# Attention stage of a hybrid encoder block: accumulator banks by turns, fill products in another order

## The diff under test

Products and weighted sums in banks 6 and 7 take the two banks by turns. The list of fill products is ordered anew; the number of products is the same, and each unit's share is now precomputed (tile 4 has its own). The V loads of the next tile are queued at the fourth unit of a tile instead of the second. For four units, the pads of the weight buffer are cleared by VectorE instead of GpSimd, at another place in the list. In the first stage, the key product of the meta and halo chunk has 288 columns instead of 384, and the copy and the store behind it are cut alike.

```diff
...
 PARTS = 'BACE'
 CELLS = {'B': (3, 4), 'A': (1, 2, 0), 'C': (5, 6, 7)}
 SBANK = {'B': 0, 'A': 2, 'C': 4}
-XBANK, YBANK, PBANK = 0, 6, 7
+XBANK = 0
 EDGE = 6 * 256
 PTW = EDGE + 256
...
     zg = lambda c, a=0, b=8: [('z', c, g) for g in range(a, b)]
     qg = lambda c: [('q', c, fc) for fc in range(KC)]
-    fill = {0: zg(0, 0, 6) + qg(1) + zg(0, 6), 1: zg(1, 0, 4) + qg(2) + zg(1, 4, 6), 2: zg(1, 6) + zg(2, 0, 2) + qg(3) + zg(2, 2, 4),
-            3: zg(2, 4) + zg(NCH, 0, 2) + zg(3, 0, 4), 4: zg(3, 4, 6) + qg(4) + zg(3, 6)}
-    for t in range(5, 12):
-        fill[t] = zg(t - 1, 0, 4) + qg(t) + zg(t - 1, 4, 6)
-    fill[12] = zg(10, 6) + zg(11) + zg(9, 6)
+    fill = {0: zg(0, 0, 6) + qg(1) + zg(0, 6), 1: zg(1, 0, 6) + qg(2) + zg(1, 6), 2: zg(2, 0, 4) + qg(3) + zg(2, 4, 6),
+            3: zg(2, 6) + zg(NCH, 0, 2) + zg(3, 0, 6), 4: zg(3, 6) + qg(4), 5: zg(4, 0, 6) + qg(5) + zg(5, 0, 2)}
+    for t in range(6, 12):
+        fill[t] = zg(t - 1, 2, 6) + qg(t) + zg(t, 0, 2)
+    fill[12] = zg(10, 6) + zg(11, 2) + zg(9, 6)
     fill[13] = [f for c in (8, 7, 6, 5, 4) for f in zg(c, 6)]
-    return fill
+    share = {t: [len(fill[t]) * (fc + 1) // 8 - len(fill[t]) * fc // 8 for fc in range(KC)] for t in fill}
+    share[4] = [2, 2, 2, 1, 1, 1, 1, 0]
+    out = []
+    for t in range(NTL):
+        for n in share[t]:
+            out.append([fill[t].pop(0) for _ in range(n)])
+        assert not fill[t]
+    return out
 def second_stage(sg, bk):
     work = []
-    st = dict(us=0, qb=0)
+    st = dict(us=0, acc=0)
     k_free = {}
     k_seen = set()
     q_of = {}
...
         work.append(('mult', u, part, made))
         sg.mark('p_ready', ('p', u, part))
-    def weighted(u, par, bank=PBANK):
-        bk.take(('pv', u, par), (bank,))
+    def acc_bank():
+        st['acc'] = 1 - st['acc']
+        return 6 + st['acc']
+
+    def weighted(u, par):
+        bk.take(('pv', u, par), (acc_bank(),))
         work.append(('pv', u, par))
         sg.mark('product_done', ('pv', u, par))
...
     work.append(('htm',))
     sg.mark('hm_in', ('htm',), 16)
     for fc in range(KC):
-        product(('q', 0, fc), YBANK + fc % 2)
+        product(('q', 0, fc), 6 + fc % 2)
         evict(('q', 0, fc))
     for G in range(2):
-        meta(0, G, YBANK + G)
+        meta(0, G, 6 + G)
     fill = fill_of()
     left = None
...
             cb = u // 6
             work.append(('convert', cb, ('exp', u - 1, 'B')))
             sg.mark('gate_weight_cast%d' % (cb % 2) if cb < 8 else 'out_weight_cast%d' % (cb % 2), ('w3', cb), 16)
-        if t in (4, 13) and fc < 2:
-            work.append(('rezero', u))
-            sg.mark('p_zeroed', ('rz', u))
-        n = len(fill[t])
-        mine = fill[t][n * fc // 8:n * (fc + 1) // 8]
+        mine = fill[u]
         scores(u)
         exponentials(u, 'B')
         if left:
             evict(left)
+        if t in (4, 13) and fc < 2:
+            work.append(('rezero', u))
+            sg.mark('p_pads_zeroed', ('rz', u))
         weights(u, 'B')
         if u > 0:
             weighted(u - 1, 0)
...
             product(mine[0], XBANK)
             evict(mine[0])
         elif mine:
-            product(mine[0], YBANK)
+            product(mine[0], acc_bank())
             evict(mine[0])
         if u > 0:
             weighted(u - 1, 1)
...
             meta(t + 1, 1, 3)
         if len(mine) == 2:
             left = mine[1]
-            product(left, YBANK)
+            product(left, acc_bank())
         for job in plan.get(u, []):
             job[0](*job[1:])
         if fc == 0 and t + 1 < NTL:
             for i in TILES[t + 1]['ch']:
                 k_need(i)
-        if fc == 1:
+        if fc == 3:
             v_need(t + 1)
         if t == NTL - 1 and fc == 1:
             weights3((0, 1, 2, 3, 4, 5, 9, 10, 11), work, sg)
...
         evict(left)
     weighted(len(UNITS) - 1, 0)
     norm(len(UNITS) - 1, 0)
-    weighted(len(UNITS) - 1, 1, YBANK)
+    weighted(len(UNITS) - 1, 1)
     norm(len(UNITS) - 1, 1)
     return work
...
             else:
                 copy(dst[:, 0:4], src(4))
                 copy(dst[:, 4:8], src(4))
-                copy(KMs[:, fc, :], ps[:, 256:384]).then_inc(at['ev', 'K', ci, fc][0], 1)
+                copy(KMs[:, fc, 0:32], ps[:, 256:288]).then_inc(at['ev', 'K', ci, fc][0], 1)
         def evict_values(q, copy, w):
             _, ci, j, cg, by, hs, vs = w
...
                     mm.then_inc(at['T', n][0], 1)
                 elif w[0] == 'K':
                     _, ci, fc, by, hs = w
-                    N = 512 if ci < NCH else 384
+                    N = 512 if ci < NCH else 288
                     b = bk.bank['K', ci, fc]
                     pe.wait_ge(*at['ev', 'T', tiles.index((ci, 3 if ci < NCH else 2))])
                     pe.wait_ge(*at['w', fc // 2])
...
                     dve.wait_ge(*at[made])
                     dve.wait_ge(*at['exp', u, part])
                     dve.eng.tensor_tensor(out=p, in0=p, in1=e, op=ALU.mult).then_inc(at['p', u, part][0], 1)
+                elif w[0] == 'rezero':
+                    u = w[1]
+                    dve.wait_ge(*at['pv', u - 2, 1])
+                    cells = PT[u % 2][:, :, 0:EDGE].rearrange('p a (c x) -> p a c x', c=6)
+                    dve.eng.memset(cells[:, :, :, 64:96], 0.0)
+                    dve.eng.memset(cells[:, :, :, 192:256], 0.0)
+                    dve.eng.memset(PT[u % 2][:, :, EDGE + 64:EDGE + 128], 0.0).then_inc(at['rz', u][0], 1)
                 elif w[0] == 'norm':
                     _, u, par = w
                     t, fc = UNITS[u]
...
                     pool.eng.memset(PT[0][:], 0.0).then_inc(at['pt0',][0], 1)
                     pool.wait_ge(*at['kT', NCH - 2])
                     pool.eng.memset(PT[1][:], 0.0).then_inc(at['pt0',][0], 1)
-                elif w[0] == 'rezero':
-                    u = w[1]
-                    pool.wait_ge(*at['pv', u - 2, 1])
-                    cells = PT[u % 2][:, :, 0:EDGE].rearrange('p a (c x) -> p a c x', c=6)
-                    pool.eng.memset(cells[:, :, :, 64:96], 0.0)
-                    pool.eng.memset(cells[:, :, :, 192:256], 0.0)
-                    pool.eng.memset(PT[u % 2][:, :, EDGE + 64:EDGE + 128], 0.0).then_inc(at['rz', u][0], 1)
                 elif w[0] == 'convert':
                     _, cb, gate = w
                     pool.wait_ge(*at[gate])
...
                         pool.wait_ge(*at['ev', 'K', ci, fc])
                     pool.eng.dma_start(out=kT_d[ci], in_=KTs[hs][:]).then_inc(at['kT', ci][0], 16)
                     if ci == NCH:
-                        pool.eng.dma_start(out=km_d, in_=KMs[:]).then_inc(at['km',][0], 16)
+                        pool.eng.dma_start(out=km_d[:, :, 0:32], in_=KMs[:, :, 0:32]).then_inc(at['km',][0], 16)
                 elif w[0] == 'vstore':
                     _, t, vs, ci, j = w
                     vr = VP0 + t * 128 if t < TA else (VS0 + (t - TA) * 128 if ci < NCH else VM)
```

## The computation

```python
def mixer_layer(x, norm_g, w_in, w_pool, pool_scale, rpb, meta_bias, w_out):
    h = rms_norm(x, norm_g)
    u, g_pool, q, k, v, g_na = jnp.split(h @ w_in, splits, axis=-1)      # six parts of 1024
    pool_out = pool_mixer(u, w_pool, pool_scale) * jax.nn.silu(g_pool)   # centred means, windows 2/4/8/16
    na_out = neighborhood_attention(q, k, v, rpb, meta_bias) * jax.nn.silu(g_na)
    return x + jnp.concatenate([pool_out, na_out], axis=-1) @ w_out
# attention: 16 heads of 64; tokens on a grid 64 wide; each query sees 8 rows x 16 columns of keys
# around it, with a relative bias, and 16 meta tokens; softmax over both. The end is rms_norm(x, final_g).
```

## The kernel as it stood

| | before |
|---|---|
| time, median of 3 runs | 1733.08 us (1731.13 to 1737.3) |
| profiled execution: its own time, its span | 1731.68 us, 1730.1 us |
| spans of the 8 cores | 1708.7 to 1730.1 us |
| TensorE matmul busy | 1650.5 us (95%) |
| VectorE, ScalarE, GpSimd busy | 960.3, 734.0, 154.8 us |
| granted TensorE clock, mean of the slowest core | 0.988 |

### Profiler output for the unedited kernel

One profiled execution on the slowest core, in us unless ns is written; L12 is line 12 of the kernel. 1 busy time (PEld: TensorE's weight loads), 2 busy tenths in 40 slices (PEclk: granted clock), 3 DMA queues, 4 the chain that ended last, 5 costly groups with the idle time before them and its releaser, 6 DMA issues.

```text
span 1730.1 us, 39490 instructions; the slowest of 8 cores (1708.7 to 1730.1 us)
## 1 busy us (share of the span) xinstructions
PE 1650.5 (95%) x14632; PEld 850.6 (49%) x14632; DVE 960.3 (56%) x1985; ACT 734.0 (42%) x1259; POOL 154.8 (9%) x262
## 2 busy tenths in 40 slices
PE   7999999999997989999999979999999999999998
PEld 3444554444454555555555544444444444444443
DVE  5344454442465655666666536655665566556654
ACT  4355543321464744656666732332333333332332
POOL 0021121112000000000122240000000000000000
PEclk9999999999998999999999989999999999999999
DMA  9799567564365567667444697552455244633421
GB/s 269 259 237 299 169 226 196 197 202 177 87 176 174 151 190 193 189 174 191 143 144 166 170 284 175 160 168 85 127 153 173 96 119 144 177 109 107 139 98 61
DMA packets 172035, 292.04 MB, mean 169 GB/s; under 512 B 72451, under 2 KB 102659, under 8 KB 163271
## 3 DMA queue, kind: packets, MB, share of 16 engines
q1 hardware_dynamic: 121367, 166.76, 32.8%
q0 software_dynamic: 37952, 95.68, 18.8%
q10 hardware_dynamic: 12528, 27.08, 4.9%
HBM read 197.70 MB, written 100.90 MB: 173 GB/s over the span
## 4 chain that ended last, share of the span: by engine, by line
PE 82%; DMA 8%; SPq 4%; ACT 2%; issue 2%; DVE 1%; POOL 0%; ACTq 0%; DVEq 0%; POOLq 0%
PE bankpair L1101 10%; PE bankquad L1101 10%; PE bankquad L1075 10%; PE bankpair L1075 9%; PE bankpair L983 9%; PE bankpair L1001 9%; PE bankquad L957 6%; PE bankquad L946 4%; PE bankpair L1058 4%; PE bankpair L946 3%; DMA sb_STG<-tf 3%; PE bankpair L957 2%; SPq L1549 2%; PE bankpair L1056 2%; PE bankpair L1034 1%
## 5 line engine op out<-in xcount | busy, mean ns | idle before, releaser
L1250 DVE TENSOR_TENSOR sb_PT<-sb_PT,sb_TF 128x768 bf16<-128x768 bf16 x320 | 155.4, 521 | 94.0 <-ACT sb_PT L1128 90.5
L1128 ACT ACTIVATE sb_PT<-bankquad 128x768 bf16<-128x768 f32 (+1 forms) x336 | 197.2, 668 | 8.7 <-ACT sb_Us L1136 8.6
L983 PE MATMUL bankpair<-sb_HT,sb_Wq 128*128 128x512 bf16 x768 | 185.0, 386 | 12.6 <-DMA sb_HT<-hT_s 8.3
L1001 PE MATMUL bankpair<-sb_Wz,sb_HT 128*128 128x512 bf16 x768 | 183.7, 383 | 10.9 <-ACT sb_Us L1136 7.9
L1075 PE MATMUL bankpair<-sb_HT,sb_Wg 128*128 128x512 bf16 x768 | 179.0, 381 | 5.8 <-DMA sb_HT<-hT_s 5.8
L1075 PE MATMUL bankquad<-sb_HT,sb_Wg 128*128 128x512 bf16 x768 | 175.6, 379 | 0.0
L1101 PE MATMUL bankpair<-sb_Wo,sb_MIX 128*128 128x512 bf16 x768 | 169.7, 379 | 0.0
L1101 PE MATMUL bankquad<-sb_Wo,sb_MIX 128*128 128x512 bf16 x768 | 167.7, 379 | 0.0
L1207 ACT ACTIVATE sb_junk<-sb_Y 128x1024 bf16<-128x1024 f32 x48 | 50.7, 1057 | 263.6 <-DVE sb_Y L1365 263.6
L1128 ACT ACTIVATE sb_PT<-bankpair 128x768 bf16<-128x768 f32 (+1 forms) x112 | 80.7, 721 | 188.4 <-PE bankpair L1034 182.0
L1056 PE MATMUL bankpair<-sb_VMb,sb_PM 128*128 128x65 bf16 x768 | 124.4, 195 | 23.1 <-DVE sb_ATT L1265 19.3
(11 more groups left out here) (136 smaller groups left out, 2111.8 us busy)
## 6 DMA issues: line engine op xcount, KB each, us to landing
sb_V<-v_s SPq DMA_DIRECT2D x224, 130.0 KB
sb_X<-xall SPq DMA_DIRECT2D x51, 512.0 KB, 6.4
sb_XR<-xall SPq DMA_DIRECT2D x48, 512.0 KB, 4.0
y<-sb_O POOLq DMA_DIRECT2D x48, 512.0 KB, 2.9
sb_HT<-hT_s SPq DMA_DIRECT2D x23, 1024.0 KB, 6.1
sb_KR<-kT_s SPq DMA_DIRECT2D x14, 1024.0 KB, 8.5
sb_UW<-u_s SPq DMA_DIRECT2D x54, 256.0 KB, 8.2
kT_s<-sb_KTs POOLq DMA_DIRECT2D x13, 1024.0 KB, 5.0
```

The source lines that it names most:

```text
L983: mm = pe.eng.matmul(banks[b][:, :], Wq[:, kc, fc * 128:(fc + 1) * 128], HT2[c % 2][:, kc, :], start=(kc == 0), stop=(kc == KC - 1))
L1001: mm = pe.eng.matmul(banks[b][:, :], src[:, kc, p0:p0 + 128], Wz[:, kc, cg * 512:(cg + 1) * 512], start=(kc == 0), stop=(kc == KC - 1))
L1128: act.eng.activation(out=weights_of(u, part), in_=src, func=AF.Exp, scale=0.125).then_inc(at['exp', u, part][0], 1)
L1250: dve.eng.tensor_tensor(out=p, in0=p, in1=e, op=ALU.mult).then_inc(at['p', u, part][0], 1)
```

## Forecast, written ahead of the run

TensorE was taken to bound the kernel (busy 1650.5 of 1730.1 us). Gains of 15, 10, 2.5 and 2.8 us, together about 30, less 6 us at the output stage, left 24 us: 1709 us, range 1701 to 1721 us.

## Measured

The kernel needs nearly the same time, 0.34% less.

| | before | after |
|---|---|---|
| time, median of 20 runs each | 1734.9 us | 1729.2 us |
| ratio of the comparable runs | | 0.9966 (95% interval 0.9954 to 0.9979) |
| profiled execution: its own time, its span | 1731.7, 1730.1 us | 1733.4, 1731.9 us |
| mean of the eight cores' spans, profiled execution | 1719.4 us | 1713.3 us |
| TensorE matmul busy, slowest core | 1650.5 us | 1657.2 us |

What follows compares the result with a forecast made beforehand.

Steps and rivals of the forecast that it cites:

- The step that failed: TensorE bounds the kernel, so each gap closed in the attention stage shortens the span almost one for one.
- 6 us at the start of the output stage: Output stage opens with a 5.8 us load wait, which gains of the last tiles lengthen; 6 us left for it.
- The strongest way to a slower end: V loads landing after their tile's first weighted sum: about 3 us at 12 tile changes, 36 us, 1745 us; slower 0.03.
- The q product's wait: One q product's 8.3 us wait for its late hidden chunk goes, with the slow stretch after it: 10 us gained.
- Banks by turns: Weighted sums using one bank wait for the previous sum's normalisation, 19.3 us in 38 waits; alternating banks gains 15 us.
- The pads: The 3.3 us wait for GpSimd's pads becomes a short VectorE job: 2.5 us gained.
- The key products: 64 key products lose 96 of their 384 columns: about 2.8 us gained.

## Review

### Why the prediction was right in its parts and wrong in its sum

The main cause of the small gain: the new order of the products removes a gap of 10.2 us in tile 2 (52.5 to 42.3 us, mean over the cores) and makes tiles 4 and 5, with the same 26 products, 8.1 us longer (76.0 to 84.1 us) and tiles 6 to 8 4.2 us longer. With the former order put back into the changed kernel, tile 2 took 51.9 us again, tiles 4 and 5 78.0 us and tiles 6 to 8 129.0 us, and the kernel ran in 1730.1 us, as against 1729.2 us. The order by itself thus brings nothing that these runs resolve; what remains, 5.9 us, is had without it. All stretches but tiles 4 to 8 together fell by 18.4 us, three quarters of the 24 us forecast; tiles 4 to 8 took 12.3 us of that back.

- **The step that failed** was that each closed gap shortens the span almost one for one. The prediction named the condition, that nothing behind the gap is late as well, but priced only one such place, 6 us at the start of the output stage. What the new order costs in tiles 4 to 8 it put at nothing; measured, the order costs 6.1 us in tiles 4 and 5 and 5.3 us in tiles 6 to 8 against the former order. The loads and stores behind the gap did not become fewer. After tile 3's stores, SyncE's queue has two key loads, a chunk, 16 value loads and eight stores to issue, 30.6 us on the slowest core (611.3 to 641.9 us), with the transfer engines at a share of 0.90 to 1.02 in its first 20 us. In the kernel before, the same work without the chunk was issued 2.6 us before tile 5 began; now that ends 4.3 us after. The new order takes two products out of tile 4, so tile 5 asks for these results earlier, and moves the fifth chunk's load from behind this work to its head. With twelve products left in tile 4 the two tiles took 79.9 us instead of 84.1 us; with the chunk's load moved back behind the value loads, 81.7 us.
- **The strongest way to a slower end** was near the place and wrong on the cause: value loads, issued two units later, landing late at each of 12 tile changes (14 tiles have 13). They landed late at one, where seven of eight cores waited for them at the start of tile 5, for 0.6 to 6.2 us, and with the loads back at the second unit that tile still took 48.9 us, against 49.5 us with them later. Later loads alone, in the kernel before, changed nothing (ratio 1.0002). They already waited behind stores, keys and a chunk in one queue.
- **The q product's wait, 10 us taken:** right, 10.2 us in tile 2, the slow stretch after it included.
- **Banks by turns, 15 us taken:** right in kind, and somewhat too large. Tiles 9 to 11 were spared the other effects; they hold six of the 38 units with a single product. There the sums had waited 3.8 us for normalisations (mean over the cores), these waits are gone, and the tiles are 3.2 us shorter. With the former order, where every unit does the same products as before, tiles 1 to 3 and 6 to 12 together lost 8.3 us. They hold 26 of the 38 units, so 15 us would have meant 10.3 us there; at this rate the whole is about 12 us (an estimate, and the later value loads are in that run too). Part turned into other waits: on the slowest core the z products wait 5.1 us in seven waits for exponentials, where there were 2.6 us in two. The Trainium skill (Perfetto Trace Analysis, section Matmuls under Optimizing Tensor Performance) says that independent matmul groups should rotate through banks so that one's evacuation overlaps the next one's matmuls. The 3.2 us of tiles 9 to 11 agree with that; the trace adds a cost, since a product that shares the banks then waits for a late normalisation, 3.75 us in tile 5.
- **The pads, 2.5 us taken:** the wait of 3.3 us went, and VectorE's three memsets take 0.38, 0.70 and 0.17 us per unit. Tile 13 stayed at 41.2 us all the same: the wait for the third stage's first chunk, which ends it, is 9.9 us instead of 5.8 us on the slowest cores, and 6.5 us instead of 2.9 us as a mean over all cores. Of the 6 us left for this give-back, 3.5 to 4.1 us were needed.
- **The key products, 2.8 us taken:** right as busy time. The 64 matmuls were busy for 11.0 us with 384 columns and are for 8.4 us with 288. In the first stage as a whole (415.6 and 414.5 us, cores from 410 to 421 us) that cannot be told from its scatter.

What stays open: the tile times come from one execution of each kernel. The longer tile 4 shortened the two tiles by 4.2 us there, but the kernel took 1729.7 us. The time is that of the slowest of eight cores, whose spans within one execution differ by 17 to 33 us; yet the mean of the cores over all comparable runs did not fall either: 1716.5 us with the longer tile 4, 1715.2 us with the later chunk load, 1715.9 us with the former order and 1714.9 us for the changed kernel (the kernel before: 1723.6 and 1724.4 us in the two rounds of these runs). The profiled execution with the longer tile 4, at 1722.3 us, was the fastest of its seven. So it is not shown that what these tiles give back reaches the kernel's time. Tiles 6 to 8 are longer with the new order by these runs; by which transfer was not tested. In tile 7 of the changed kernel ScalarE waited for a bias table on every core, for 2.8 to 4.8 us, and a q product then waited 2.2 to 4.1 us for its exponential. In the kernel before the wait for the table was 1.0 to 3.3 us, with the former order put back 0.7 to 4.3 us, and with the longer tile 4 still 2.6 to 7.3 us.

### What to carry to other kernels

When a gap is closed in a kernel whose queue of loads is nearly full, look for the next place where the same queue is late, and subtract what waits there before counting the gain. A transfer's place in a list sets its start only if the queue is free by then: read the queue's timeline from one transfer to the next, before pricing a move of two units. Where tiles differ in length, look first at what the shortest one leaves to issue: here tile 5 began 4.3 us before the first stores of tile 4 were all issued.

### What the runs showed of the hardware

A 1 MB chunk load issued among the transfers of tile 4 landed after 16.8 us, where the median over the whole span is 6.5 us (slowest core of the changed kernel). The Trainium skill (DMA: Bandwidth & Descriptors, section Issuing engines are not separate DMA queues) says that transfers started by different engines end up on the same 16 DMA engines and interleave. The trace agrees: in that stretch three queues had work, with shares of 44.7%, 20.4% and 19.6%:

```profile
q1 hardware_dynamic: 2144, 5.79, 44.7%
q0 software_dynamic: 2048, 1.03, 20.4%
q10 hardware_dynamic: 1179, 2.36, 19.6%
```

The shares alone do not explain the 16.8 us: in the kernel before they were nearly the same around tile 4 (47.0%, 21.6% and 20.0%), and the chunk load, there issued behind the value loads and stores, landed after 9.9 us.

On some cores TensorE also stopped in the middle of a unit's scores, with nothing in the profile that it waited for, for 4.10 us on core 5 of the changed kernel (last field: idle time before, and its cause):

```profile
720.89 0.64 PE L1044 MATMUL bankquad<-sb_QT,sb_KR 64*64 64x192 bf16 x11 [4.10 <-issue]
```

Between 690 and 860 us of the kernel before, the longest such stop on any core was 1.4 us. What it waited for was not tested.
